# Expert blocks of a mixture-of-experts stage, worked off in pairs

**Profiler page.** How to read it: one execution, slowest core, us unless ns; L and a number is a source line. 1 busy time by engine, 2 the same in 40 slices (tenths; PEclk the granted TensorE clock), 3 DMA queues, 4 the chain that set the end, 5 groups by cost and what they waited for, 6 DMA issues and landing times.

```text
span 768.9 us, 17047 instructions
## 1 busy us (share of the span) xinstructions
PE 671.7 (87%) x7414; PEld 504.2 (66%) x7414; DVE 358.2 (47%) x743; ACT 215.3 (28%) x540; POOL 102.1 (13%) x130
## 2 busy tenths in 40 slices
PE   6999999999988889987899989979794299999933
PEld 5874887878867788876854447755364277777711
DVE  3330129996147778784622330565346722222217
ACT  4250104331332232454430111331412012222214
POOL 0040000000283800000000000000000133443210
PEclk9999999999999999997799999998896589999976
DMA  8833322000220100024216420124459489999735
GB/s 273 331 110 109 110 90 75 1 1 0 64 67 4 58 5 5 12 58 165 71 47 206 187 74 36 35 77 134 187 202 403 170 296 408 407 405 404 282 128 230
DMA packets 43535, 113.95 MB, mean 148 GB/s; under 512 B 10203, under 2 KB 14741, under 8 KB 42156
## 3 DMA queue, kind: packets, MB, share of 16 engines
q1 hardware_dynamic: 38004, 102.18, 35.8%
q0 software_dynamic: 4864, 8.53, 3.1%
q10 hardware_dynamic: 592, 2.13, 0.7%
HBM read 105.88 MB, written 16.24 MB: 159 GB/s over the span
## 4 chain that ended last, share of the span: by engine, by line
PE 77%; DVE 15%; DMA 3%; issue 3%; ACT 2%; SPq 0%; POOLq 0%; DVEq 0%
PE bank L928 56%; PE bank L1635 7%; PE bank L932 5%; PE bank L1649 4%; PE bank L1621 3%; DVE arena L2096 1%; PE bank L1643 1%; DMA arena<-pair_d 1%; DMA arena<-in_x_prompt 1%; DVE arena L2590 1%; DMA arena<-hn_d,arena 1%; DVE arena L2155 1%; ACT arena L1835 1%; DVE arena L2173 1%; DVE arena L2582 1%
## 5 line engine op out<-in xcount | busy, mean ns | idle before, releaser
L928 PE MATMUL bank<-arena 64*64 64x64 f32 (+9 forms) x5614 | 503.1, 290 | 53.6 <-DMA arena<-pair_d 10.8
L928 PEld LDWEIGHTS bank<-arena 64*64 64x64 f32 (+4 forms) x5614 | 370.1, 155 | 176.7 <-issue 111.1
L932 PE MATMUL bank<-arena 128*128 128x128 f32 (+5 forms) x392 | 54.4, 289 | 21.0 <-DVE arena L2173 9.8
L1635 PEld LDWEIGHTS bank<-arena 128*64 128x64 f32 x1024 | 57.2, 136 | 19.8 <-issue 19.8
L932 PEld LDWEIGHTS bank<-arena 128*128 128x128 f32 (+5 forms) x392 | 47.7, 160 | 32.5 <-DVE arena L2173 11.0
L884 POOL DMA_INDIRECT arena<-hn_d,arena x16 | 16.7, 1043 | 365.8 <-DVE arena L2529 345.3
L1635 PE MATMUL bank<-arena 128*64 128x128 f32 x1024 | 62.2, 273 | 0.0
L2550 DVE TENSOR_TENSOR arena<-bank,arena 128x512 f32<-128x512 f32 x32 | 22.2, 692 | 54.0 <-PE bank L1621 54.0
L1740 ACT COPY arena<-bank 128x260 f32<-128x260 f32 x40 | 14.8, 375 | 102.6 <-PE bank L928 102.6
L888 POOL DMA_INDIRECT pair_d<-arena x32 | 31.8, 993 | 60.2 <-ACT arena L1962 53.2
L2373 DVE TENSOR_TENSOR arena<-arena,bank 128x512 f32<-128x512 f32 x14 | 9.6, 686 | 57.1 <-PE bank L928 57.1
(11 more groups left out here) (258 smaller groups left out, 560.2 us busy)
## 6 DMA issues: line engine op xcount, KB each, us to landing
arena<-in_w_exp_gate SPq DMA_DIRECT2D x32, 512.0 KB, 10.6
arena<-in_w_exp_up SPq DMA_DIRECT2D x32, 512.0 KB, 13.0
arena<-in_w_exp_down SPq DMA_DIRECT2D x32, 512.0 KB, 14.0
arena<-in_w_in SPq DMA_DIRECT2D x4, 2048.0 KB, 8.7
arena<-in_x_prompt SPq DMA_DIRECT2D x8, 512.0 KB, 6.5
arena<-in_w_out SPq DMA_DIRECT2D x2, 2048.0 KB, 7.4
arena<-in_cache_mem_k SPq DMA_DIRECT2D x8, 512.0 KB, 8.0
arena<-in_cache_mem_v SPq DMA_DIRECT2D x8, 512.0 KB, 3.7
```

The source lines that it names most:

```text
L928: last[0] = pe.matmul(out, lhsT, rhs, start=start, stop=stop, skip_group_check=True)
L932: last[0] = pe.transpose(out, in_, ident[0:n, 0:n])
L1635: ins = pe.matmul(o[BS * g:BS * g + BS, 0:2 * BS].rearrange("p (a f) -> p a f", a=2), rows[:, k, :], w[:, 0:2, lo:lo + BS], start=k == 0, ...
```

**Timings so far.**

| | before |
|---|---|
| time, median of 3 runs | 772.25 us (768.22 to 772.42) |
| profiled execution, time | 770.75 us |
| profiled execution, span | 768.9 us |
| granted TensorE clock, mean | 0.929 |
| PE busy | 671.7 us (87%) |
| DVE busy | 358.2 us (47%) |
| ACT busy | 215.3 us (28%) |
| DMA | 113.95 MB, mean 148 GB/s |

**Task.**

```python
for gi in range(N_GROUPS):
    hg = jnp.einsum('nd,edf->nef', hf, lp['w_exp_gate'][gi])
    hu = jnp.einsum('nd,edf->nef', hf, lp['w_exp_up'][gi])
    act = jax.nn.silu(hg) * hu * gate[:, gi, :, None].astype(hf.dtype)
    out = out + jnp.einsum('nef,efd->nd', act, lp['w_exp_down'][gi])
```

**Change tried.** Two blocks in a row share one PSUM bank for their gate and up products. One silu and one multiplication treat both; then both activations are transposed, one copy takes both back, and both down products follow. Row transpositions come two at a time. The pair's products are formed one pair ahead. The load for block b waits for the same down product as before. The diff, without the overflow path:

```diff
+        def pair_of(o, a):
+            return o[:, 0:2 * P].rearrange("p (b a f) -> p b a f", b=2, a=2)[:, :, a, :]
...
-        silu, act_e, actT = [arena[:, at["maskAB"] + i * BS:at["maskAB"] + (i + 1) * BS] for i in range(3)]
+        silus, acts = [arena[:, at["swamask"] + i * P:at["swamask"] + (i + 1) * P].rearrange("p (b f) -> p b f", b=2)
+                       for i in range(2)]
+        actTs = arena[:, at["maskAB"]:at["maskAB"] + P].rearrange("p (b n) -> p b n", b=2)
+        silu, act_e, actT = silus[:, 0, :], acts[:, 0, :], actTs[:, 0, :]
...
-            def activation_transposed():
+            def activation_transposed(j):
                 for g in range(2):
                     rows = slice(BS * g, BS * g + BS)
-                    ins = pe.matmul(bA[rows, 0:BS], act_e[rows, :], ident[rows, rows], start=True, stop=True,
-                                    skip_group_check=True)
+                    ins = pe.matmul(bA[rows, j * BS:(j + 1) * BS], acts[rows, j, :], ident[rows, rows], start=True,
+                                    stop=True, skip_group_check=True)
                 return ins
...
-            def gate_up(b):
-                p = b // 2
-                pe.wait_ge(s_wgu[b % NW], b // NW * 32 + 32)
+            def gate_up(p):
                 pe.wait_ge(s_vx, 2 * p + 2)
-                gate_up_products(bG[b % 2], xTe[p % 2][:, :, b % 2 * BS:b % 2 * BS + BS], we[b % NW]).then_inc(s_pG, 1)
+                for j in range(2):
+                    b = 2 * p + j
+                    pe.wait_ge(s_wgu[b % NW], b // NW * 32 + 32)
+                    ins = gate_up_products(bG[p % 2][:, j * P:(j + 1) * P], xTe[p % 2][:, :, j * BS:j * BS + BS],
+                                           we[b % NW])
+                ins.then_inc(s_pG, 1)
 
             rows_T(0, 0)
             rows_T(0, 1)
             rows_T(1, 0)
             gate_up(0)
-            for b in range(NE):
-                if b + 1 < NE:
-                    gate_up(b + 1)
-                pe.wait_ge(s_vm, b + 1)
-                activation_transposed().then_inc(s_pA, 1)
-                if b + 3 < NE:
-                    rows_T((b + 3) // 2, (b + 3) % 2)
-                pe.wait_ge(s_aa, b + 1)
-                pe.wait_ge(s_wd[b % NW], b // NW * 16 + 16)
-                if b >= 2:
-                    pe.wait_ge(s_ay, b - 1)
-                down_products(b).then_inc(s_pY, 1)
+            rows_T(1, 1)
+            for p in range(PAIRED):
+                if p + 1 < PAIRED:
+                    gate_up(p + 1)
+                pe.wait_ge(s_vm, p + 1)
+                activation_transposed(0)
+                activation_transposed(1).then_inc(s_pA, 1)
+                if p + 2 < PAIRED:
+                    rows_T(p + 2, 0)
+                    rows_T(p + 2, 1)
+                pe.wait_ge(s_aa, p + 1)
+                for b in (2 * p, 2 * p + 1):
+                    pe.wait_ge(s_wd[b % NW], b // NW * 16 + 16)
+                    if b >= 2:
+                        pe.wait_ge(s_ay, b - 1)
+                    down_products(b).then_inc(s_pY, 1)
...
-            for b in range(NE):
-                act.wait_ge(s_pG, b + 1)
-                act.activation(silu, bG[b % 2][:, 0:BS], ACT.Silu).then_inc(s_as, 1)
-                act.wait_ge(s_pA, b + 1)
-                act.copy(actT, bA[:, 0:BS]).then_inc(s_aa, 1)
-                act.wait_ge(s_pY, b + 1)
-                if b >= NB3:
-                    act.wait_ge(s_ys[b % NB3], b // NB3 * 16)
-                act.copy(yb[b % NB3], bY[b % 2][:, :]).then_inc(s_ay, 1)
+            for p in range(PAIRED):
+                act.wait_ge(s_pG, p + 1)
+                act.activation(silus, pair_of(bG[p % 2], 0), ACT.Silu).then_inc(s_as, 1)
+                act.wait_ge(s_pA, p + 1)
+                act.copy(actTs, bA[:, 0:P].rearrange("p (b n) -> p b n", b=2)).then_inc(s_aa, 1)
+                for b in (2 * p, 2 * p + 1):
+                    act.wait_ge(s_pY, b + 1)
+                    if b >= NB3:
+                        act.wait_ge(s_ys[b % NB3], b // NB3 * 16)
+                    act.copy(yb[b % NB3], bY[b % 2][:, :]).then_inc(s_ay, 1)
...
-            for n in range(3):
+            for n in range(4):
                 rows_out(n)
-            for b in range(NE):
-                dve.wait_ge(s_as, b + 1)
-                tt(act_e, silu, bG[b % 2][:, BS:2 * BS], ALU.mult).then_inc(s_vm, 1)
-                if b + 3 < NE:
-                    rows_out(b + 3)
+            for p in range(PAIRED):
+                dve.wait_ge(s_as, p + 1)
+                tt(acts, silus, pair_of(bG[p % 2], 1), ALU.mult).then_inc(s_vm, 1)
+                if p + 2 < PAIRED:
+                    rows_out(2 * p + 4)
+                    rows_out(2 * p + 5)
```

More of the change, by code:

```diff
@@ L1634, in gate_up_products @@
                         lo = k * FH + BS * g
-                        ins = pe.matmul(o[BS * g:BS * g + BS, 0:2 * BS].rearrange("p (a f) -> p a f", a=2),
+                        ins = pe.matmul(o[BS * g:BS * g + BS, :].rearrange("p (a f) -> p a f", a=2),
                                         rows[:, k, :], w[:, 0:2, lo:lo + BS], start=k == 0, stop=k == KD - 1,
@@ L1648, in down_products @@
                 for n in range(2):
-                    ins = pe.matmul(bY[b % 2][BS * n:BS * n + BS, :], actT, wdn[b % NW][:, n * 512:(n + 1) * 512],
+                    ins = pe.matmul(bY[b % 2][BS * n:BS * n + BS, :], actTs[:, b % 2, :], wdn[b % NW][:, n * 512:(n + 1) * 512],
                                     start=True, stop=True, skip_group_check=True)
@@ L1692, in _ @@
                     pe.wait_ge(s_ow, n * 48 + 48)
-                    gate_up_products(bG[0], xTo, we[0]).then_inc(s_oP, 1)
+                    gate_up_products(bG[0][:, 0:P], xTo, we[0]).then_inc(s_oP, 1)
                     pe.wait_ge(s_oV, n * 2 + 2)
                     pe.matmul(banks[1][0:BS, 0:BS], act_e, ident[:, 0:BS], start=True, stop=True)
-                    activation_transposed().then_inc(s_oP, 1)
+                    activation_transposed(0).then_inc(s_oP, 1)
                     pe.wait_ge(s_oA, n * 3 + 2)
```

**Predicted.** TensorE was taken to bound the expert loop: 3 to 5 us saved over 16 pairs, against about 1 us of exposed eviction, 2 to 4 us net, partly eaten by later weights; 770.0 us, range 765.5 to 774.5.

**Effect.**

| | before | after |
|---|---|---|
| time, median of 20 runs each | 770.8 us (765.51 to 777.9) | 776.37 us (768.66 to 779.9) |
| profiled execution, span | 768.9 us | 776.7 us |
| first row transposition to end of last down product | 122.0 us | 125.8 us |
| PE busy | 671.7 us | 669.3 us |
| DMA | 113.95 MB | 113.94 MB |

What follows compares the result with a forecast made beforehand.

Steps and rivals of the forecast that it cites:

- TensorE sets the time, 0.2 to 0.3 us per pair to be had, 2 to 4 us net: Expert loop: TensorE bounds it; pairing removes seams, 3 to 5 us over 16 pairs, 2 to 4 us net of TensorE alone.
- the one visible gap of 0.17 us: TensorE's weight loads before each activation transposition, 0.17 us; forecast to be paid once per pair.
- The fourth row transposition's eviction is exposed, about 1 us, once: Right before the second pair's products: eviction of 0.69 us, with hand-over about 1 us, exposed once, against the gain.
- The stream ends near 724, shifts by 4 to 5 us to 728, where the last pair wants the last weights: Weight reloads: a later first reload moves their end from near 724 to near 728 us, eating part of the gain.
- The strongest way to the other side: the stream shifts by 7 us or more, the last pair waits some 4 us, 775 us: Loop's end: last pair waits for weights, both downs still behind it, about 775 us; slower by over 1% given 0.06.

**Why the prediction was wrong.**

It forecast 770.0 us (765.5 to 774.5), no change beyond 1%. Measured were 776.37 against 770.8 us in 20 runs each, 0.6% slower, interval 0.38% to 0.82%. The kernel was expected to come out slightly faster, 770.0 us against the 772.25 known then, and came out slower.

**The main cause.** The paired order makes the reload of expert weights start later, and the paired loop then waits for the weights. The times in this paragraph count from the first row transposition, where the loop starts. The first reload is released by the first down product. With four gate and up products and three row transpositions ahead of that, it is issued after 14.7 us and not after 8.65; for five microseconds the DMA queues move 44 GB/s where they moved 359. The last weights land 5.0 us later (117.3 against 112.3). Of this the slack of the unpaired kernel, from the landing of the last weights to their first use, takes 3.4 us; to the 1.6 that remain the pair adds a tail of 2.2 us more behind the last weights (8.6 against 6.4 us, since both activations, both copies and both down products follow). Together that is 3.8 us, the measured growth of the loop from 122.0 to 125.8 us; some 0.7 us more passed from the last down product to the end of the kernel (31.8 against 31.1), and 4.5 us are 0.6%. Moving the stream alone shows it from both sides: the unpaired kernel with its reloads held back by 7.5 us lost 2.4 us in the loop and 0.37% (0.04% to 0.71%) in time, and the paired kernel with its gate and up slots released earlier gave 4.2 us back and was level with the unpaired one (ratio 1.0008, 0.9967 to 1.0049). With the last twelve blocks' weights not loaded the paired loop no longer waits and is 11.4 us shorter, which is by how much the last weights come late in it (11.3).

**"TensorE sets the time, 0.2 to 0.3 us per pair to be had, 2 to 4 us net."** That TensorE sets the time was right of the unpaired loop: with four blocks' weights not loaded it took 122.0 us as before. It was wrong of the paired one, which waits for weights. The gain per pair was sized too small, 0.2 to 0.3 us against 0.58. A pair takes 6.83 us against 7.41, 0.58 less: 0.14 at the transposition of the activations, 0.19 at that of the rows, 0.15 at the downs, 0.10 at the gate and up products. With the last twelve blocks' weights not loaded the paired loop took 114.4 us, 7.6 less than the unpaired one and not 2 to 4, and the kernel 0.9% less time. The forecast started from the one visible gap of 0.17 us and added little for the rest, although all four kinds of products became shorter per pair. What makes them so, the change of kind itself or the semaphore waits that stand at each change and are halved too, no run separates. The Trainium skill, Perfetto Trace Analysis, section Identifying the Most-Contended Engine, says that the share of time in which TensorE is busy with matmuls is not a good measure of how close it is to its roofline. This trace agrees: TensorE was busy for 10.00 of every 10 us in the unpaired loop, and 8% of a pair's time could be saved all the same.

**"The fourth row transposition's eviction is exposed, about 1 us, once."** Right: the products of the second pair waited 0.8 us for it.

**"The stream ends near 724, shifts by 4 to 5 us to 728, where the last pair wants the last weights."** This is the step that failed: it placed the end of the reload stream too early, and so took the wait of the paired loop for about nothing. The shift was sized right (5.0 us); the end it starts from was 4 us too early. It was read off the falling GB/s, as the moment at which the bytes are through at full rate. But the last up weights of the unpaired kernel land at 728.1 us: the DMA share falls slowly, from 0.97 at 716 to 718 us to 0.79 at 722 to 724 and 0.07 at 728 to 730. Why it falls slowly is open, since the traces do not separate the DMA engines. The Trainium skill, DMA: Bandwidth & Descriptors, section Why a DMA increments its semaphore by 16 and not by 1, says that a transfer's engines finish independently, and that only the full count means that all data is there. The slow fall fits that, but no run here tests it.

So the slack before the last use (731.5) was 3.4 us, where an end near 724 makes it 7.5. The other side of the comparison was off as well. Counted from the first row transposition (615.8), the forecast had the paired loop want its last weights after 111 to 112 us and get them after 112. Without waits it wants them after 106.0, and it gets them after 117.3. What TensorE gained did not add to the result: it only made TensorE arrive earlier.

**"The strongest way to the other side: the stream shifts by 7 us or more, the last pair waits some 4 us, 775 us."** The mechanism is what happened, with a smaller shift. The wait isn't at the last pair alone: there it is 1.24 us, but from 691 us on six products waited, 8.5 us in all, and behind the longest wait (2.58 us) the 32 matmuls that followed took 3.24 us where others take 1.97. It was left outside the range because the end of the stream was misread, and the longer tail behind the last weights was named ("both downs still behind it") and not priced; it measured 2.2 us more than in the unpaired loop.

**What the experiments corrected.** The explanation was first put so that the landing follows the start of the stream microsecond by microsecond. That fell: with the first pair's down products moved ahead the stream started 3.7 us earlier and the last weights landed 2.2 earlier; with the gate and up slots released earlier it was 7.7 and 4.3. Behind the earlier start a second hole follows in both (209 and 270 GB/s in one window of 5 us). The bytes that are through when the queues have filled come nearer to the landings. In the first 35 us the unpaired loop moved 12.3 MB, the paired one 10.0. How far a paired order with no hole at all would come under the unpaired kernel was not tried; 114.4 us is the loop that TensorE alone needs.

**What to carry to other kernels.**

In a loop that lives on a prefetched ring, a reorder of the compute engine also reorders the releases: count when the first slot comes free, and how many bytes the queues miss until they are full again. Take the slack from the landing of the last transfer against the start of the instruction that needs it, not from the fall of the bandwidth. If that slack is smaller than the delay plus the longer tail, as here 3.4 against 5.0 + 2.2 us, the loop gets longer however much faster the engine is; release the slots earlier, or keep the first releases where they were.

**What the runs showed of the hardware.**

In this loop TensorE's matmuls took 0.58 us less per pair of blocks when they were issued in half as many groups, 6.83 against 7.41 us, with the same products and with the engine shown as busy throughout in both. Whether the switch between kinds of products or the semaphore waits at each switch make the difference is not shown.

A wait of 2.58 us for weights was followed by a lower clock: 0.50 was granted from 702 to 704 us, the level of 1.2 GHz, and 0.83 on average in that stretch of 10 us. The waits of 0.36 to 1.88 us in the same loop left their stretches at 1.00, the level of 2.4 GHz. The timeline of the paired kernel shows products of one block before that wait and those behind it (start, length, line, idle before):

```profile
696.51 1.92 PE L1642 MATMUL bank<-arena 128*64 128x128 f32 x32
701.00 3.24 PE L1642 MATMUL bank<-arena 128*64 128x128 f32 x32 [2.58 <-DMA arena<-in_w_exp_up]
```

The same stands in two more traces: with the first pair's down products moved ahead, the 32 matmuls behind a wait of 2.40 us took 3.49 us, and with four blocks' weights not loaded in the paired kernel, those behind 2.49 us took 3.40. With slots released earlier the longest wait was 1.90 us, and the clock stayed at 1.00 from 680 to 730 us. The 1.3 us that the products took longer did not lengthen the loop here, since the next weights still came 0.69 us after TensorE was ready for them.
